# A sparse-attention and convolution block on eight cores: convolution inputs re-laid through DRAM, attention scores moved up, and two heads multiplied at a time

**Profile.** One profiled execution on the slowest core, in us unless ns is written; L12 is line 12 of the kernel. 1 busy time (PEld: TensorE's weight loads), 2 busy tenths in 40 slices (PEclk: granted clock), 3 DMA queues, 4 the chain that ended last, 5 costly groups with the idle time before them and its releaser, 6 DMA issues.

```text
span 208.5 us, 3164 instructions; the slowest of 8 cores (193.6 to 208.5 us)
## 1 busy us (share of the span) xinstructions
PE 172.5 (83%) x1214; PEld 142.9 (69%) x1214; DVE 147.2 (71%) x312; ACT 72.3 (35%) x134; POOL 49.5 (24%) x39
## 2 busy tenths in 40 slices
PE   0019997698999999999939199899999999799970
PEld 0019986695489998999839188266596479797820
DVE  2995999975332038999999999980995789752124
ACT  2014225452751029420200020034959553633130
POOL 2911565443004600700000000024612027000001
PEclk9999999999855599999988759999999999669997
DMA  5999999999999999801431199970002910000002
GB/s 101 267 341 325 311 329 342 332 302 320 334 338 330 341 355 330 284 20 37 94 72 30 24 281 305 402 324 0 0 3 50 394 58 2 3 0 0 0 0 101
DMA packets 9630, 39.01 MB, mean 187 GB/s; under 512 B 1296, under 2 KB 3472, under 8 KB 7824
## 3 DMA queue, kind: packets, MB, share of 16 engines
q1 hardware_dynamic: 9616, 38.82, 57.0%
HBM read 37.01 MB, written 0.52 MB: 180 GB/s over the span
## 4 chain that ended last, share of the span: by engine, by line
PE 41%; DVE 21%; SPq 14%; DMA 13%; issue 4%; ACT 4%; POOL 2%; DVEq 0%; POOLq 0%; ACTq 0%
SPq L388 10%; DVE parts L1022 8%; DMA scale_w<-w_scale 7%; DMA gate_w<-w_gate 6%; PE psum L735 5%; SPq L351 4%; DVE tie L1147 4%; PE psum L756 3%; PE psum L493 3%; PE psum L683 3%; PE psum L699 3%; PE psum L720 3%; PE psum L427 3%; DVE pr L1214 2%; DVE parts L1019 2%
## 5 line engine op out<-in xcount | busy, mean ns | idle before, releaser
L427 PE MATMUL psum<-kvp,xt 128*128 128x192 f32 x128 | 25.0, 355 | 0.0
L427 PEld LDWEIGHTS psum<-kvp,xt 128*128 128x128 f32 x128 | 23.1, 208 | 0.0
L1022 DVE SCALAR_TENSOR_TENSOR parts<-scale_w,small,parts 128x128 f32<-128x128 f32 x48 | 22.2, 516 | 0.0
L1147 DVE TENSOR_SCALAR_CACHE_REDUCE tie<-lower,small 128x1024 f16<-128x1024 uint16 x16 | 20.5, 1279 | 0.5
L419 PE MATMUL psum<-ones,parts 128*128 128x1 f32 x32 | 5.4, 273 | 18.1 <-DVE parts L1022 18.1
L1147 DVE TENSOR_SCALAR_CACHE_REDUCE tie<-upper,small 128x1024 f16<-128x1024 bf16 x15 | 19.2, 1278 | 0.4
L530 PE MATMUL psum<-h,ag_w 128*128 128x158 f32 x128 | 19.0, 310 | 0.0
L1285 POOL TENSOR_TENSOR sqacc<-sqacc,sq 128x1024 f32<-128x1024 f32 x6 | 14.3, 2384 | 18.4 <-ACT sq L801 18.4
L530 PEld LDWEIGHTS psum<-h,ag_w 128*128 128x128 f32 x128 | 18.4, 199 | 0.1
L419 PEld LDWEIGHTS psum<-ones,parts 128*128 128x128 f32 x32 | 5.2, 227 | 19.3 <-issue 13.7
L735 PEld LDWEIGHTS psum<-v,pt 128*128 128x128 f32 x128 | 17.0, 213 | 0.5 <-ACT pt L947 0.2
(11 more groups left out here) (197 smaller groups left out, 343.3 us busy)
## 6 DMA issues: line engine op xcount, KB each, us to landing
scale_w<-w_scale SPq DMA_DIRECT2D x8, 512.0 KB, 16.1
xt<-x_t SPq DMA_DIRECT2D x8, 512.0 KB, 18.3
ag_w<-w_ag SPq DMA_DIRECT2D x4, 1024.0 KB, 20.5
gate_w<-w_gate SPq DMA_DIRECT2D x8, 512.0 KB, 9.4
wo<-w_out SPq DMA_DIRECT2D x2, 2048.0 KB, 12.5
shift_w<-w_shift SPq DMA_DIRECT2D x3, 1024.0 KB, 22.7
q_w<-w_q SPq DMA_DIRECT2D x1, 2048.0 KB, 26.6
gc_w<-w_gc SPq DMA_DIRECT2D x1, 2048.0 KB, 22.4
```

Source lines behind the costliest of these rows:

```text
L427: last = nc.tensor.matmul(psum[:, b // 2, (b % 2) * KV:(b % 2 + 1) * KV], xt[:, j, b * P:(b + 1) * P], kvp[:, j % 2, :], start=(j == 0 and ...
L1022: ins = V.scalar_tensor_tensor(out=dst, in0=scale_w[:, j, k, :], scalar=c, in1=dst, op0=ALU.mult, op1=ALU.add)
L1147: link(V.tensor_scalar(tie[:], digit, at_least, None, ALU.is_ge, ALU.add, accum_out=cnt))
```

**Old kernel.**

- time, median of 3: 209.64 us (207.51 to 219.55)
- profiled execution, its own time: 210.72 us
- its span, slowest core (3): 208.5 us
- spans of the other cores: 193.6 to 205.3 us
- busy, share of the span: PE / DVE / ACT / POOL: 83% / 71% / 35% / 24%
- chain that ended last, by engine: PE 41%, DVE 21%, SPq 14%, DMA 13%
- DMA issues of the stacked copy (L388) in that chain: 10%
- PE busy from 98.0 to 122.5 us: 15.88 of 24.50 us, clock 0.83
- PE busy from 141.0 to 159.7 us: 18.70 of 18.70 us, clock 1.00
- PE busy from 166.5 to 178.0 us: 10.84 of 11.50 us, clock 1.00
- PE busy from 178.0 to 190.0 us: 11.18 of 12.00 us, clock 0.72
- PE busy from 190.0 to 208.5 us: 12.18 of 18.50 us, clock 0.94

**Computes.**

```python
q, k, v, g_att, q_i, k_i, w_i, u_glu, g_conv = split(h @ w_in)      # h = rmsnorm(x, g_pre)*(1+scale)+shift, S = D = 1024
# mixer A, for blocks of 128 queries; one shared k/v head, 8 query heads of 64, 4 indexer heads
iscore = sum_h w_i[t,h] * relu(q_i[t,h] . k_i[s]);  causal mask
sel    = top_k(iscore, 256)                                           # which 256 keys each query sees
s      = (q . k_sel) * 64**-0.5 - slopes[h] * (t - sel)
y_att  = softmax(s) @ v_sel * silu(g_att)
# mixer B
a, g   = split(u_glu);  u = a * sigmoid(g)
y      = causal_depthwise_conv(u, w_dw, width 31) + b_dw
y_conv = (silu(layernorm(y)) @ w_pw2 + b_pw2) * silu(g_conv)
# output; gate = (silu(c) @ w_ada + b_ada)[2D:3D]
out    = x + gate * rmsnorm(concat(y_att, y_conv) @ w_out, g_post)
```

**Modification.**

- The stacked copy of u is made by writing u to a DRAM tensor (3 stores) and reading it back in the stacked layout (8 loads), in place of 32 SBUF-to-SBUF copies. The last step of taps uses 96 rows, as only 31 of 32 taps exist, and two memsets fall away.
- On TensorE the order is now q, the attention gate product, all scores, the convolution taps, the convolution gate with mean, variance and gate partial sums, then the gate rows and the pointwise product. The first half of the output projection, on the convolution branch, now stands between the transposes of the first heads. ScalarE evicts in the same order; its Sign pass over the scores stands behind the gate rows.
- The gate vector's partial sums sit in one PSUM bank, the bias is added by two small products and `g_post` is multiplied in at half width before the sum over strips.
- Two heads are multiplied at a time, with v (128x64) as weights and the transposed probabilities moving. The result is already transposed, so the attention gate is scaled by the reciprocal denominators and transposed instead. Probabilities have four buffers in place of two.
- Each count over the 16-bit halves is split: a compare over 512 keys without accumulation, and one over the other 512 that adds the first and accumulates. The conv gate's VectorE operation leaves the search.

The diff, cut to its core:

```diff
 EARLY = 3
...
-VARIANCE_AFTER, RSTD_AFTER, POINTWISE_AFTER = 0, 2, 10
...
 
...
-        O_BANK = [4, 4, 4, 4, 7, 7, 4, 4]
...
-        GATE_PART = (2, 4)
+        O_BANK = (4, 7, 4, 7)
+        BANK_PART, GATE_ROW = 2, (7, 4)
...
+            load(ga_w[:], w_ga, s_gaw)
             load(gc_w[:], w_gc, s_gcw)
-            load(ga_w[:], w_ga, s_gaw)
...
+            sp.wait_ge(s_shr, 2)
+            load(brow[:], b_gate[0:1, :], s_post)
+
+            def spill(chunks):
+
+                c, n = chunks[0], len(chunks)
+                sp.wait_ge(s_u, chunks[-1] + 1)
+                sp.dma_start(u_rows[c * P:(c + n) * P, :].rearrange("(c p) t -> p c t", p=P), u[:, c:c + n, :])\
+                    .then_inc(s_spill, 16)
+
+            def stack(chunks, kept, ready):
+
+                c, n = chunks[0], len(chunks)
+                sp.wait_ge(s_spill, 16 * kept)
+                dst = (u4a if c < EARLY else u4b)[:].rearrange("p c g t -> p (c g) t")
                 for s in range(STACK):
                     width = min(SPAN, EXT - s)
-                    for g in range(STACK):
-                        dst = u4a if chunks[0] < EARLY else u4b
-                        sp.dma_start(dst[s * GRP:(s + 1) * GRP, :, g, 0:width],
-                                     u[g * GRP:(g + 1) * GRP, chunks[0]:chunks[-1] + 1, s:s + width]).then_inc(ready, 16)
...
+                    sp.dma_start(dst[s * GRP:(s + 1) * GRP, :, 0:width], src).then_inc(ready, 16)
+
+            spill(range(2))
+            spill(range(2, EARLY))
             sp.wait_ge(s_lg, NI)
+            stack(range(EARLY), 2, s_u4[0])
+            spill(range(EARLY, CC))
             sp.wait_ge(s_wip, 1)
-            sp.wait_ge(s_u, EARLY)
-            stack(range(EARLY), s_u4[0])
-            sp.wait_ge(s_u, CC)
-            stack(range(EARLY, CC), s_u4[1])
+            stack(range(EARLY, CC), 3, s_u4[1])
             sp.wait_ge(s_agp, 2 * CC)
             for k in range(KC):
-                load(gate_w[:, k, :], w_gate[k], s_gw[k])
-            sp.wait_ge(s_qp, 1)
...
             sp.wait_ge(s_dgu, 1)
             load(wo[:, CC:KC, :], w_out[:, CC:KC, :], s_wo[1])
             sp.wait_ge(s_sc, 2 * NH)
             load(wo[:, 0:CC, :], w_out[:, 0:CC, :], s_wo[0])
...
             def gate_partials():
...
+                pe.wait_ge(s_sce, 2 * NH)
                 for k in range(KC):
-                    strip = 32 * (k % 4)
-                    pe.wait_ge(s_gw[k], 16)
+                    pe.wait_ge(s_gw[k // 2], 32)
                     for a in range(2):
-                        ins = nc.tensor.matmul(psum[strip:strip + 32, GATE_PART[a], :], c_pad[:, k, :],
-                                               gate_w[:, k, halves(a)], start=(k < 4), stop=(k >= 4))
+                        strip = HD * a + GRP * (k % 2)
+                        nc.tensor.matmul(psum[strip:strip + GRP, BANK_PART, :], c_pad[:, k, :], gate_w[:, k, halves(a)],
+                                         start=(k < 2), stop=(k == KC - 1))
+                pe.wait_ge(s_post, 48)
+                for a in range(2):
+                    ins = nc.tensor.matmul(psum[HD * a:HD * a + GRP, BANK_PART, :], ident[0:1, 0:GRP], brow[:, halves(a)],
+                                           start=False, stop=True)
                 ins.then_inc(s_gpart, 1)
...
                     for m in range(STEPS):
+                        rows = GRP * min(STACK, TAPS - STACK * m)
                         for g in range(STACK):
                             last = nc.tensor.matmul(psum[g * GRP:(g + 1) * GRP, BANK_CONV, c * P:(c + 1) * P],
-                                                    tap_w[:, c, g, m, :], stacked(c)[:, g, STACK * m:STACK * m + P],
+                                                    tap_w[0:rows, c, g, m, :],
+                                                    stacked(c)[0:rows, g, STACK * m:STACK * m + P],
                                                     start=(c == 0 and m == 0), stop=(c == CC - 1 and m == STEPS - 1),
...
+            def gate_rows(a):
+
+                pe.wait_ge(s_gmul, 1)
+                nc.tensor.matmul(psum[:, GATE_ROW[a], :], ones[HD * a:HD * a + HD, :], gate_parts[HD * a:HD * a + HD, :],
+                                 start=True, stop=True).then_inc(s_gsum, 1)
+
...
+            def scores():
...
+                pe.wait_ge(s_u, CC)
+                for n in range(2 * NH):
+                    if n >= 4:
+                        pe.wait_ge(s_sce, n - 3)
+                    bank = SCORE_BANK[n % 4]
+                    nc.tensor.matmul(psum[:, bank, :], q[:, n // 2, :], k_hi[:, halves(n % 2)], start=True, stop=False)
+                    nc.tensor.matmul(psum[:, bank, :], q[:, n // 2, :], k_lo[:, halves(n % 2)], start=False, stop=True)\
...
+            attention_gate()
+            value_bias()
+            scores()
+            conv_taps()
...
             pe.wait_ge(s_gcw, 16)
-            pe.wait_ge(s_u, 3)
-            value_bias()
-
-            for n in range(CC):
-                if n == CC - 1:
-                    gate_partials()
-                    conv_mean()
-                own_product(BANK_GC, gc_w, n, s_gcp)
-
-
-            pe.wait_ge(s_q, 2)
...
+            conv_rstd()
+            pe.wait_ge(s_gas, 1)
+            gate_rows(0)
+            gate_rows(1)
+            pointwise()
+
+            def conv_output(pair):
+
+                if pair == 0:
+                    pe.wait_ge(s_wo[1], 16)
+                    pe.wait_ge(s_gcs, 1)
+                    pe.wait_ge(s_kept, 5)
+                    pe.wait_ge(s_pwb, CC)
+                pe.wait_ge(s_yconv, pair + 1)
+                for k in range(CC + 2 * pair, CC + 2 * pair + 2):
+                    for a in range(2):
+                        nc.tensor.matmul(psum[:, BANK_OUT + a, :], yt[:, k, :], wo[:, k, halves(a)], start=(k == CC),
+                                         stop=False)
...
+            def turn_gate(n):
+
+                if n == 0:
                     pe.wait_ge(s_grow, 2)
-                if i == GROUPS[2][0]:
-                    pe.wait_ge(s_ya, 1)
-                if i == 0:
...
+                    pe.wait_ge(s_ya, n - 1)
+                pe.wait_ge(s_gsc, n + 1)
+                nc.tensor.transpose(psum[:, O_BANK[n], 0:P], gat[:, 0, n * P:(n + 1) * P], ident).then_inc(s_gtt, 1)
+
+            def values(n):
+
+                if n == 0:
                     pe.wait_ge(s_v, 1)
+                pe.wait_ge(s_gtk, n + 1)
+                pe.wait_ge(s_ptc[0], 2 * n + 2)
+                pe.wait_ge(s_ptc[1], 2 * n + 2)
                 for b in range(TB):
-                    if b == 4:
-                        pe.wait_ge(s_ptc[1], i + 1)
-                    last = nc.tensor.matmul(psum[:, O_BANK[i], i * HD:(i + 1) * HD], pt[:, i % 2, b * P:(b + 1) * P],
-                                            v[:, b, :], start=(b == 0), stop=(b == TB - 1))
+                    for m in range(2):
+                        last = nc.tensor.matmul(psum[m * HD:(m + 1) * HD, O_BANK[n], 0:P], v[:, b, :],
...
-                    if j == 2:
+                    last = nc.tensor.matmul(psum[:, BANK_OUT + a, :], yt[:, n, :], wo[:, n, halves(a)], start=False,
+                                            stop=(n == CC - 1))
+                    if n == CC - 1:
...
             turn(0)
...
+            turn(1)
+            turn_gate(0)
+            conv_output(0)
+            turn(2)
+            values(0)
+            conv_output(1)
+            turn(3)
+            turn_gate(1)
+            turn(4)
+            values(1)
+            output_product(0)
+            turn(5)
+            turn_gate(2)
+            turn(6)
+            values(2)
             output_product(1)
-            output(2)
+            turn(7)
+            turn_gate(3)
             output_product(2)
+            values(3)
+            output_product(3)
...
                     nc.scalar.activation(yp[:, n, :], psum[:, BANK_PW2, n * P:(n + 1) * P], ACT.Identity,
...
-            act.wait_ge(s_gpart, 1)
-            for a in range(2):
-                nc.scalar.copy(gate_bc[:, halves(a)], psum[:, GATE_PART[a], :]).then_inc(s_gkept, 1)
             keep_mean()
             square()
+            silu_halves(BANK_GC, gct, s_gcp, s_gcs)
             keep_variance()
             diagonal()
+            act.wait_ge(s_gpart, 1)
+            nc.scalar.activation(gate_parts[:], psum[:, BANK_PART, :], ACT.Copy, scale=float(D) ** 0.5).then_inc(s_gkept, 1)
             keep_rstd()
-            silu_halves(BANK_GC, gct, s_gcp, s_gcs)
-
...
-                act.wait_ge(s_sc, n + 1)
...
-                    if SWISH_AFTER[c] == n:
-                        swish(c)
-                if n == BIAS_AFTER:
-                    pointwise_bias()
-                if n == SIGN_AFTER:
-
-                    act.wait_ge(s_theta, 1)
-                    nc.scalar.activation(shp[:], xs[:], ACT.Sign, bias=theta, scale=-1.0, accum_out=signs).then_inc(s_signs, 1)
```

(175 more changed lines are left out.)

179 lines of the change are left out of this document (45 added, 134 removed).

**Forecast.** It took TensorE, nearly always busy, and VectorE's search to share the path. From about 96 us on, 5 to 6 us before the heads and 3 to 4 us after, about 9 us in all, gave 200.5 us, range 193 to 209.

**Effect.** New time over old: 0.9585, so faster.

| | before | changed |
|---|---|---|
| time, median | 211.79 us (207.51 to 219.55, 4 runs) | 200.0 us (199.73 to 216.38, 4 runs) |
| undisturbed runs, mean | 208.6 us (2 runs) | 199.9 us (3 runs) |
| ratio of these | | 0.9585 (95% interval 0.9465 to 0.9704) |
| span of the profiled cores | 193.6 to 208.5 us | 196.3 to 197.7 us |
| PE / DVE / ACT / POOL busy, share of the span | 83 / 71 / 35 / 24% | 80 / 73 / 36 / 24% |

A forecast was written before the change was run, and what follows sets the result against it.

The forecast's parts named there:

- The gate weights land over 10 us sooner, and scores fill the hole: DMA queue and TensorE: with 11 issues for 32 the weights land over 10 us sooner; scores fill 98 to 122 us.
- The threshold would come some 10 us earlier: VectorE's search: about 6 us from the gate step leaving it, 3 to 6 us from split counts in 31 steps.
- The search must end before any head can start: Before the heads: VectorE's search shares the path with TensorE, whose work limits what the earlier threshold is worth.
- New gaps of perhaps 8 us before the pointwise product: TensorE before the pointwise product: normalisation and swish lose the scores that covered them, perhaps 8 us of new gaps.
- First transposes 4 to 8 us earlier: Start of the head phase: the first transposes were expected 4 to 8 us earlier.
- 3 to 4 us after them: Head phase: 3 to 4 us gained; value products save about 7, waits 2 to 4, the moved product returns 6.9.
- the 2 to 4 us of saved waits: Head phase: four buffers and a shorter last step were to save another 2 to 4 us of waits.
- The way to the other side: ScalarE's Sign pass ends one serial chain, the first head starts later: about 215 us; chance of slower 0.09.

**Why the prediction was right, and what it had wrong.**

It forecast 200.5 us, 193 to 209, and 200.0 us was measured. The total was right, in part by luck: of its parts one was wrong outright, the threshold gave little more than half of what was forecast, and the share given to the rest does not match what each does alone. That the middle of the forecast was met within 0.5 us is luck, as the stages gained 5.8 us and not 9, and the slowest core made up the difference.

**The main cause** is the stacked copy of u. Its 32 small DMAs took 21.6 us of the issue queue (95.98 to 117.56 us), made the taps, TensorE's convolution products, wait 3.97 and 4.65 us, and put the gate partial sums, and behind them all scores and ScalarE's Sign pass, 9 us back (53.2 us after the search's first count, 44.2 with the relay). With this relay alone, 3 stores to DRAM and 8 loads in place of the copies, put into the old kernel, it took 200.56 us, undisturbed 196.99 and 199.77 against 207.01 before; with the whole change it takes 200.0. From the first count to the last output product it took 110.7 us, 116.3 before and 110.5 with the whole change. All the rest, put in without the relay (the 32 copies back in the changed kernel), took 113.4 us there, and 204.5 us in time against 209.6 (undisturbed means). So the rest gains about half as much by itself and adds nothing measurable to the relay: both remove the same late chain.

**"The gate weights land over 10 us sooner, and scores fill the hole."** Right: the last landed 40.0 us after the first count in place of 51.2. But the prediction treated the relay as one term among several, and by itself it suffices. In the old order the gate partial sums ended 1.95 us after that landing, on seven of eight cores before and on all with the relay, so the weights are what held them last. Earlier weights alone would give less: on core 3 the taps ended at 122.96 us, the products behind them took 6.08 us and the 32 gate products take 3.64 us without a wait, an estimate of 133 us for the end that was at 137.4, so about half of the 9 us. The rest is the taps' two waits; no run separates the two. In the new order TensorE does not ask for those weights before 136.2 us.

**"The threshold would come some 10 us earlier."** It came 5.7 us earlier on the mean of the cores (64.9 for 70.6 us after the first count). The gate step left the search, as said, and a step of the search fell from 1.77 to 1.63 us, within the stated 0.1 to 0.2 us. The gate step's wait was 4.6 us on the mean of the cores, where the forecast took the 5.33 of one. What was missed is contention: on one core five instructions of the search took 4.2 us more than their like (0.69, 1.82, 1.35, 1.63 and 1.06 us for 0.35, 0.75, 0.35, 0.75 and 0.16), each of them while GpSimd worked. The mean of the cores is 4.4 us, against 0.9 before. With the counts in one piece in the changed kernel it is 1.1 us, and the threshold came only 1.1 us later.

**"The search must end before any head can start", and its shortening gives part of the gain.** In the old order it gives nothing up to the first row maximum: with the counts split and the gate step taken out of the search there, its threshold came 8 us earlier, and VectorE then waited for ScalarE's Sign pass, by 8.9 to 18.4 us, because Sign stood behind the twelfth score eviction and the scores behind the gate weights. The wait of 2.33 us for Sign in the trace before, 2.3 to 2.4 us on every core, was the sign that this search had slack. A wait of the same kind, of 5.33 us for the conv gate, was part of the same late chain and vanished with the relay alone.

**New gaps of perhaps 8 us before the pointwise product.** Right in kind. TensorE's idle pieces were 3.13, 3.69, 2.36 and 1.96 us, 11.1 us in all; the first two, 6.8 us, stand ahead of the pointwise product, the others between it and the conv-branch product. TensorE was busy for 2.31 of the 9 us from 141 to 150 us, and its granted clock was 0.63 of full there and 0.70 from 150 to 156 us, between its two levels of 1.2 and 2.4 GHz; the pointwise product took 5.49 us where it took 3.73 us before at clock 1.00.

**"First transposes 4 to 8 us earlier."** They came 6.7 us earlier (75.5 for 82.2).

**"3 to 4 us after them."** This is the step that failed. From the first transpose to the last output product the eight cores took 35.0 us, 34.1 before. The value products did fall. The 17.0 us of the forecast are of a core at a lowered clock; on the five cores at clock 1.00 they fell from 15.1 to 7.9 us, by the 7 forecast. It takes the alternation of the two heads to get that: with one head after the other they took 13.3 us and the kernel 207.09. Against it stands the conv-branch product, 7.4 us, which before ran while the first head was not ready anyway (it ended at 166.56 us; the first exp had begun at 164.45 and takes 1.15). The term that failed is the 2 to 4 us of saved waits: TensorE was idle for 1.8 us of this phase before, so that there was no more to save, and for 3.4 us after. Two of the cores took 38.2 and 38.4 us, the others 33.5 to 34.0: on those two the granted clock was 0.50 from 156 to 162 us, where core 2 had 1.00. With the product put back ahead of the transposes the time was 200.25 us: there it delays the first head by 7.3 us and shortens the rest by 7.8.

The Trainium skill, TensorEngine Tiling (Array Packing), section "When to Use Tiling", offers the swap of stationary and streaming operands with two column tiles when the right-hand side's free size is 64 or less. The trace agrees, 7.9 us for 15.1, and the run with one head after the other, at 13.3 us, adds a condition on the order of the instructions.

**The way to the other side**, that ScalarE's Sign pass would stand at the end of one serial chain and the time be about 215 us, did not come true in the changed kernel: Sign ended at 148.66 us and the scan of the search at 149.51. It is near, though. With the 32 copies in that order, the taps ended 3 us later, Sign at 152.77 us on one core, and the search waited 6.81 us for it (mean of the cores 4.8).

Not tried: the quicker search together with the relay in the old order, where VectorE is the largest part of the chain (57% of the span, the search's counts alone 21%). That its 4 us would count there is not shown.

**What to carry to other kernels.**

Count the issues on a DMA queue before the bytes: 32 copies of 19 to 59 KB at about 0.6 us of issue each delayed eight large weight loads that had nothing to do with them, and what waited for those loads (two engines' order of work, a gate step in a third engine's search) looked like separate problems. When a wait of the bounding engine is ended by another engine, making the first one quicker buys only more waiting; remove the late input first, and look again at which engine bounds. Before a product is moved, ask whether it now runs in time that is idle anyway; moved into the busy phase it costs its full length.

**What the runs showed of the hardware that was not expected.**

VectorE and GpSimd held each other up, but only for some forms. The 512-wide compare took 1.35 us instead of 0.35 and the 512-wide pass with two tensor inputs 1.63 instead of 0.75 while GpSimd ran products of 1.26 and 1.31 us, and they ended 0.15 and 0.54 us after those products; a 1024-wide compare with accumulation kept its 1.28 us beside the same kind of product, which kept its 1.26. In the other direction GpSimd's 0.72 us addition took 2.58 us beside VectorE's scan and ended 0.51 us after it, and the pointwise product, which needs that addition, began 0.11 us later. The Trainium skill, SBUF — State Buffer, section "SBUF: two separate sides", calls the pair of ports that the two engines share an exclusive lock, taken by a VectorE operation with two SBUF inputs or in a two-port mode, and leaves the compare that writes out its accumulator out of these modes. The traces agree: each delayed operation ended shortly after the one it ran beside, and the accumulating compare was not delayed.
